# Quarters of the down weights: loads and stores moved to SyncE's queue, their sums to VectorE

## The diff under test

The loads of the quarters and the stores of their sums are issued by SyncE, between its weight loads; the four subtractions of each tile are made by VectorE, two in the even pair (at product 6) and two in the odd pair (at product 3), the last tile's in down product 0. The loads have a semaphore of their own (`quarters`). In block 3 the load of tile n-1 is issued after pair n's weight loads, once TensorE is done with tile n-2, and the sample product of tile n-1 is multiplied in pair n, one pair later than before; the last one, the copy of the partial sums and the final sample sums move some pieces into down product 0.

```diff
+        def load_quarters(k):
+            src = t["w_down"][2 * k * 128:2 * (k + 1) * 128, :].rearrange("(x p) n -> p x n", p=128)
+            sp.dma_start(wq[:, :, :].rearrange("p (x h) n -> p x (h n)", x=2), src).then_inc(quarters, 16)
+
+        def load_for_t(k):
+            if k == 0:
+                all_stored(sp, h2_stored)
+            else:
+                sp.wait_ge(wq_moved, 16 * k)
+            load_quarters(k)
+
+        def store_t(k):
+            sp.wait_ge(t_summed, 4 * k + 4)
+            sp.dma_start(t["wF"][k], wq[:, :, :]).then_inc(wq_moved, 16)
+
+        def load_for_sample(k):
+            if k == 0:
+                sp.wait_ge(d_y[Y_BUF[C12]], 64)
+            else:
+                sp.wait_ge(in_parts, k)
+            load_quarters(k)
...
+                        if b < 2 and b + n > 0:
+                            k, odd = divmod(b * NPAIRS + n - 2, 2)
+                            if odd:
+                                if k >= 0:
+                                    store_t(k)
+                            else:
+                                load_for_t(k)
+                        if b == SAMPLE_BLOCK + 1 and n:
+                            load_for_sample(n - 1)
...
+                    if r == 0 and (p, k) == (0, 3):
+                        load_for_t(DEPTH - 1)
+                    if r == 0 and (p, k) == (1, 7):
+                        store_t(DEPTH - 1)
+                    if r == ROUNDS - 1 and (p, k) == (0, 3):
+                        load_for_sample(DEPTH - 1)
...
-        def t_sum(i):
-            out, left, right = ((0, 1, 0), (1, 3, 1), (3, 3, 0), (2, 2, 3))[i]
-            return pool.tensor_tensor(wq[:, out, :], wq[:, left, :], wq[:, right, :], ALU.subtract).then_inc(t_summed, 1)
-
-        def load_quarters(k):
-            src = t["w_down"][2 * k * 128:2 * (k + 1) * 128, :].rearrange("(x p) n -> p x n", p=128)
-            pool.dma_start(wq[:, :, :].rearrange("p (x h) n -> p x (h n)", x=2), src).then_inc(wq_moved, 16)
...
-                if r == 0:
-                    t_step(g)
-                if b == SAMPLE_BLOCK + 1:
-                    if n:
-                        pool.wait_ge(in_parts, n)
-                    else:
-                        pool.wait_ge(d_y[Y_BUF[C12]], 64)
-                    load_quarters(n)
...
-            pe.wait_ge(wq_moved, 32 * DEPTH + 16 * (n + 1))
+            pe.wait_ge(quarters, 16 * (DEPTH + n + 1))
...
-                    if b == SAMPLE_BLOCK + 1 and p == 3:
-                        sample_parts(n)
+                    if b == SAMPLE_BLOCK + 1 and n and p == 3:
+                        sample_parts(n - 1)
...
-                        if r == ROUNDS - 1 and p == 0 and i in (2, 3):
-                            sample_sum(i - 2)
+                        if r == ROUNDS - 1 and p == 0 and i == 3:
+                            sample_parts(DEPTH - 1)
+                        if r == ROUNDS - 1 and p == 0 and i in (6, 7):
+                            sample_sum(i - 6)
...
-                if r == ROUNDS - 1:
-                    parts()
...
+                    if r == ROUNDS - 1 and (p, k) == (0, 5):
+                        parts()
...
+        def t_sum(k, i):
+            out, left, right = ((0, 1, 0), (1, 3, 1), (3, 3, 0), (2, 2, 3))[i]
+            dve.wait_ge(quarters, 16 * (k + 1))
+            if i:
+                dve.wait_ge(t_summed, 4 * k + i)
+            sub(wq[:, out, :], wq[:, left, :], wq[:, right, :]).then_inc(t_summed, 1)
...
+                        if b < 2 and pair < 2 * NPAIRS - 2 and p == (6, 3)[pair % 2]:
+                            for i in (2 * (pair % 2), 2 * (pair % 2) + 1):
+                                t_sum(pair // 2, i)
...
+                    if r == 0 and p == 0 and 4 <= k < 8:
+                        t_sum(DEPTH - 1, k - 4)
...
-                    if r == ROUNDS - 1 and p == 0 and k in (3, 4):
-                        sample_y(k - 3)
+                    if r == ROUNDS - 1 and p == 0 and k in (8, 10):
+                        sample_y((k - 8) // 2)
```

More of the change, by code:

```diff
@@ L2586, in ffn_parts @@
     x_loaded = [P.sem(f"f_dx{i}") for i in range(2)]
-    d_g, d_out = P.sem("f_dg"), P.sem("f_dout")
+    d_g, d_out, quarters = P.sem("f_dg"), P.sem("f_dout"), P.sem("f_quarters")
     d_x, d_y, s_stored = P.sem2("f_dres"), P.sem2("f_dy"), P.sem2("f_s_stored")
@@ L2695, in main @@
                     if p == min(T_AT) and r == 0 and k == 0:
-                        sp.wait_ge(wq_moved, 32 * DEPTH)
+                        sp.wait_ge(wq_moved, 16 * DEPTH)
                 load_raw(sp, i)
@@ L2802, in pool_part @@
             if r == 0:
-                pool.wait_ge(wq_moved, 32 * DEPTH)
+                pool.wait_ge(wq_moved, 16 * DEPTH)
             else:
@@ L2993, in parts @@
             act.wait_ge(in_parts, DEPTH)
-            act.wait_ge(made, product_end(FB * NPAIRS - 1, PRODUCTS - 1, 1))
             act.activation(parts_sb[:, :], ps[SAMPLE_BANK][:, :], ACT.Copy).then_inc(copied, 1)
```

## What the kernel has to compute

```python
D_MODEL = 1024; SEQ = 2048; DEC_BATCH = 8; DEC_SEQ = 4; FFN_HIDDEN = 2816
...
    h2 = rms_norm(x1, norm2_g) * (1.0 + scale2) + shift2
    ff = (jax.nn.silu(h2 @ w_gate.astype(f32)) * (h2 @ w_up.astype(f32))) @ w_down.astype(f32)
    y = x1 + gate2 * ff
```

## Baseline

| what | value |
|---|---|
| time, median of 3 runs | 2734.29 us (2733.14 to 2734.5) |
| profiled execution | 2731.9 us, span 2730.1 us |
| busy share of the span | PE 94%, weight load 81%, VectorE 73%, ScalarE 47%, GpSimd 19% |
| share of the chain that ended last: PE, VectorE, transfers | 59%, 8%, 4% (`f_wq` loads alone 3%) |
| 1400 to 1500 us (round 0): PE, VectorE busy, DMA share | 95.58 us, 95.81 us, 0.87 |
| 2000 to 2100 us (block 2): PE, VectorE busy, DMA share | 99.48 us, 86.99 us, 0.87 |
| 2300 to 2400 us (block 3): PE, VectorE busy, granted clock | 78.11 us, 65.72 us, 0.90 |
| PE waits from 1310 to 1800 us for VectorE's sums of products | 21.1 us, 11 waits |
| PE waits for VectorE's low parts in the down products, 1300 us to the end | 10.6 us, 3 waits, longest 8.4 us |
| `f_wq` loads, issue to landing | 4.6 us least, 7.0 us median, 19.2 us most |

### Profiler output for the unedited kernel

The page is one execution under the profiler, slowest core; times in us unless marked ns, Lnnn a source line. Parts: engine busy times, 40 slices in busy tenths (PEclk is TensorE's granted clock), DMA queues, the critical chain, the costliest instruction groups (busy, mean ns, idle before and its releaser), DMA issues.

```text
span 2730.1 us, 46745 instructions
## 1 busy us (share of the span) xinstructions
PE 2575.6 (94%) x17757; PEld 2214.9 (81%) x17757; DVE 1983.1 (73%) x3672; ACT 1285.1 (47%) x2509; POOL 507.8 (19%) x632
## 2 busy tenths in 40 slices
PE   5999999999999999998999899989999998888998
PEld 3678887777787778787999899978899997787787
DVE  6657886567767468677999999837698996665546
ACT  4221222247889465665554554535445553443443
POOL 2107787430001000000223121200000100000000
PEclk8999999999999999999999999999999999998999
DMA  9663334753433985445898789787777767766774
GB/s 331 204 191 114 128 119 136 283 175 125 127 110 120 386 320 194 156 151 166 272 312 261 225 266 294 270 273 230 237 218 231 226 195 226 228 210 230 228 225 158
DMA packets 407081, 583.52 MB, mean 214 GB/s; under 512 B 35105, under 2 KB 295969, under 8 KB 396866
## 3 DMA queue, kind: packets, MB, share of 16 engines
q1 hardware_dynamic: 380152, 428.96, 48.9%
q0 software_dynamic: 24256, 150.70, 16.4%
q10 hardware_dynamic: 2450, 0.87, 0.1%
HBM read 447.76 MB, written 199.27 MB: 237 GB/s over the span
## 4 chain that ended last, share of the span: by engine, by line
PE 59%; DVE 8%; DMA 4%; ACT 3%; issue 3%; SPq 1%; POOL 0%; DVEq 0%; ACTq 0%
PE f_ps L2860 23%; PE f_ps L2902 14%; PE c_ps_w L2165 6%; DMA f_wq<-in_w_down_dram 3%; PE a_o_ps L406 2%; PE a_s_ps L377 2%; DVE f_ws L3045 2%; PE a_t_ps L388 2%; PE c_ps_glu L2140 2%; PE b_ps_t L1787 1%; ACT a_probs L444 1%; PE a_o_ps L414 1%; PE b_ps_o L1824 1%; PE b_ps_s L1799 1%; DVE f_s L3053 1%
## 5 line engine op out<-in xcount | busy, mean ns | idle before, releaser
L2860 PEld LDWEIGHTS f_ps<-f_x,f_ws 128*128 128x128 f32 x7392 | 905.2, 191 | 52.1 <-issue 46.1
L2860 PE MATMUL f_ps<-f_x,f_ws 128*128 128x256 f32 (+1 forms) x7392 | 910.7, 286 | 35.6 <-DVE f_sl L3108 22.4
L2902 PE MATMUL f_ps<-f_ws 128*128 128x512 f32 x1848 | 422.9, 391 | 10.6 <-DVE f_ws L3045 10.6
L2902 PEld LDWEIGHTS f_ps<-f_ws 128*128 128x128 f32 x1848 | 347.9, 189 | 85.8 <-DVE f_ws L3045 11.9
L946 PE MATMUL p_out_ps<-p_w,p_hT 128*128 128x512 f32 x1620 | 380.0, 392 | 1.3 <-DVE p_qk L1222 1.1
L946 PEld LDWEIGHTS p_out_ps<-p_w,p_hT 128*128 128x128 f32 x1620 | 300.8, 188 | 73.5 <-issue 11.6
L3045 DVE TENSOR_TENSOR f_ws<-f_raw,f_ws 128x1024 fp32r<-128x1024 f32 x208 | 269.2, 1300 | 124.1 <-ACT f_ws L2961 123.8
L3045 DVE TENSOR_TENSOR f_ws<-raw,f_ws 128x1024 fp32r<-128x1024 f32 x210 | 262.9, 1257 | 115.9 <-ACT f_ws L2961 115.5
L2961 ACT ACTIVATE f_ws<-raw 128x1024 fp32r<-128x1024 f32 x210 | 220.9, 1057 | 208.5 <-PE f_ps L2902 111.2
L2961 ACT ACTIVATE f_ws<-f_raw 128x1024 fp32r<-128x1024 f32 x208 | 218.8, 1057 | 210.8 <-PE f_ps L2902 103.5
L2978 ACT ACTIVATE f_us<-f_ps 128x256 f32<-128x256 f32 (+1 forms) x264 | 100.0, 384 | 205.4 <-PE f_ps L2860 203.6
(11 more groups left out here) (381 smaller groups left out, 3769.1 us busy)
## 6 DMA issues: line engine op xcount, KB each, us to landing
scratch_aF<-f_stage SPq DMA_DIRECT2D x44, 896.0 KB, 6.6
out_dram<-in_cache_k_dram POOLq DMA_DIRECT2D x8, 4088.0 KB, 14.6
out_dram<-in_cache_v_dram POOLq DMA_DIRECT2D x8, 4088.0 KB, 14.4
raw<-in_w_gate_dram SPq DMA_DIRECT2D x88, 256.0 KB, 5.1
raw<-in_w_up_dram SPq DMA_DIRECT2D x88, 256.0 KB, 5.4
f_raw<-in_w_gate_dram SPq DMA_DIRECT2D x88, 256.0 KB, 4.7
f_raw<-in_w_up_dram SPq DMA_DIRECT2D x88, 256.0 KB, 5.3
f_wq<-in_w_down_dram POOLq DMA_DIRECT2D x22, 1024.0 KB, 7.3
```

The lines of the kernel that those rows point to most:

```text
L2860: mm = pe.matmul(ps[bank][:, 0:w], ws[s % SLOTS][:, y, j * 512 + k * 128:j * 512 + (k + 1) * 128], x_half(b, p, z)[:, k], start=(p < 3 and ...
L2902: mm = pe.matmul(ps[bank][:, :], slot[:, y, j * 128:(j + 1) * 128], slot[:, z, 512:1024], start=(p < 3 and k == 0 and x == 0), stop=(k == ...
```

## On the chip

Faster: a run takes 1.1% less time than it did.

The changed kernel takes 2703.43 us (median of 3 runs, 2699.64 to 2705.55) against 2734.29 us: a ratio of 0.9886, with a 95% interval of 0.9864 to 0.9909. It is faster by 31 us, not by the 65 us that were forecast, and outside the range of 2649 to 2692 us.

A forecast was written before the change was run, and what follows sets the result against it. The FFN was taken as bound by TensorE, with VectorE close behind in round 0. Gains of 50 us (block 3), 8 (last down products) and 7 (round 0) made 65 us, so 2669 us, 8 in 10 between 2649 and 2692.

The forecast's parts named there:

- Block 3: Round 1, block 3: TensorE's 47.6 us of stands for sample quarters go once loads are issued a pair ahead; some 50 us back.
- The few us that were held back for SyncE's own waits: Block 3: SyncE's weight loads now wait for the slot too, so of 54 us only some 50 were counted.
- Round 0: VectorE is full; moving the subtractions from GpSimd to it gives back about 11 us over eleven tiles, 7 counted.
- VectorE may now stand for a late load: Round 0: the reason given for counting only 7 of the 11 us of relief.
- The relief of VectorE: Round 0: roughly 3.5 us lost per tile beside GpSimd's subtractions, against 2.5 us per tile for VectorE's own; about 11 us.
- The last down products: At their start the sample rows' residual makes TensorE stand up to 8.4 us; later sample sums give 8 us back.
- The way to the other side: SyncE's in-order queue holds weight loads up 7.0 us in each of 22 tiles, 154 us: 2823 us; slower 0.04.

## Looking back

### Why the prediction was wrong

The main cause of the smaller gain: in the changed kernel VectorE stood seven times, 49.5 us in all, for loads of down weights that SyncE issued too late, which made blocks 0 and 1 longer by 27 to 30 us. With the load alone put ahead of the pair's weight loads in SyncE's order, VectorE stood for 7.8 us, blocks 0 and 1 fell from 507.9 to 478.2 us and the kernel took 2675.39 us, 28 us less than the changed one.

Point by point:

- **Block 3: 50 us forecast, 56.8 us measured. The size was right, the reason in part.** The step was that TensorE stands for sample quarters whose loads are put behind a cache copy and are issued in the pair that uses them. With the load issued a pair ahead on SyncE's queue the 47.6 us of waits are gone, the granted clock of the block rises from 0.92 to 1.00, and it shrinks from 288.3 to 231.5 us, 1.0 us of it by a sample product that moved out. The few us that were held back for SyncE's own waits were not needed. But not each load stood behind a copy, as the prediction had it: four of the eleven did. These landed in 17.6 to 18.7 us, the seven others in 5.3 to 5.7 us, and the four made 44.6 of the 47.6 us. And a queue without the copies did not shorten a landing: with the loads put ahead of the pair's weight loads on SyncE's queue, three in round 0 that were issued 1 to 2 us after a copy landed in 16.4 to 18.1 us, and seven that met no copy in 4.9 to 5.2 us. In block 3 the four loads beside a copy are now issued 20 us before their use, more than the 18.7 us of before; by these figures the earlier issue is what ended the waits. No run had the earlier issue alone.
- **Round 0: 7 us of gain forecast, 28.4 us of loss measured. This step failed**, twice over. First, "VectorE may now stand for a late load" was priced at 4 us (11 us of relief, of which 7 were counted), and the stands came to 49.5 us, of which 27 to 30 us showed in the time. The prediction took up how long a load needs to land, not when SyncE issues it. SyncE's queue runs in order, and the load stood behind eight weight loads and a store, each of which took 0.8 to 2.6 us to issue in the first stand; in the second one weight load alone took 7.65 us. With that and a landing of 8.5 us (median) the tile came after VectorE had reached product 6 of the same pair, where the subtractions stand in its order.
- **The relief of VectorE, the second failure, was right in busy time and wrong in kernel time.** Forecast were 38.5 us (3.5 per tile) won back from GpSimd's disturbance for 27.5 us (2.5 per tile) of new work, 11 us in all. In blocks 0 and 1 VectorE was busy for 406.5 us without any subtractions, 443.7 us with those of GpSimd and 432.7 us with its own and the loads issued earlier. So the disturbance was 37.2 us, the new work 26.2 us and the relief the 11 us of the forecast. But the blocks took 453.8, 478.2 and 478.2 us: the disturbance cost 24.3 us of time, and so did the new work. The move wins nothing, even with the loads in time. Why the 11 us bought nothing is not parted: with its own subtractions VectorE still stood for 7.8 us for `f_wq`, and waited 10.4 us for stores of staged sums where it had waited 3.5 us.
- **The last down products: 8 us of gain forecast, 3.8 us of loss measured. This step failed as well.** The step was that the sample rows' residual, 11.43 us in landing, makes VectorE and so TensorE stand for up to 8.4 us at the start of the last down products. That wait was put in the wrong round. Before the change TensorE waited for 8.4 us in the down products of round 0, for weights behind fourteen loads of x on SyncE's queue, and for only 2.2 us in those of round 1, although VectorE stood there for 9.5 us on the residual. The first wait was not touched (6.4 us after). In the last round a new stand came: the second final sample sum had moved behind piece 10, the last of down product 0, and TensorE stood for 3.40 us, until 2515.82 us, for the bank that the sum reads. With the two sums after pieces 7 and 8, in place of 8 and 10, the last stretch took 221.2 us in place of 226.5. Another 1.0 us of the loss is the sample product that came over from block 3.
- **The way to the other side**, weight loads held up on SyncE's in-order queue, was named rightly as SyncE's order, but with the wrong victim. With the subtractions left on GpSimd and SyncE issuing the same loads and stores, blocks 0 and 1 took 478.2 us against 479.5 before, so the weights were not late; VectorE's tile was. Half of the gain went, not all of it.

The Trainium skill, "Perfetto Trace Analysis", section Optimizing Scalar/DVE Operations, says that GpSimd and VectorE share a read port of SBUF, so that moving operations between the two might not help. The runs agree with that outcome: the sums cost 24.3 us of time on GpSimd, 27.5 us on VectorE when made late, and 24.3 us there when the loads were issued earlier.

The Trainium skill, "DMA: Bandwidth & Descriptors", section Issuing engines are not separate DMA queues, says that issuing from several engines only saves the sequencer's time to initiate a transfer, "which is usually small relative to the DMA itself". Here it was not small: one weight load was issued in 0.37 us, another, 3.6 us after the issue of a cache copy, in 7.65 us, half of the 15.7 us from its issue to its landing.

### What to carry to other kernels

Before a load is moved to a busy in-order queue, find the row in which it will be issued: what stands ahead of it there, how long those issues take in that stretch, and which engine will meet the wait. A wait on an idle engine (GpSimd, 149.5 us) showed no cost in the time; a third of it on an engine that is nearly full cost 27 to 30 us. Time won back on such an engine is not yet time of the kernel: 11 us less of VectorE's work bought none here. And cut a wait's total by stretch before it is counted: the longest of three waits, 8.4 of 10.6 us, lay in another round.

### What the runs showed that was not expected

- The time that SyncE needs to issue one load varied by a factor of twenty. GpSimd issued a 4 MB cache copy at 1394.21 us; three weight loads after it were still issued in 0.37 to 0.51 us each, and the fourth, at 1397.84 us, took 7.65 us. In blocks 0 and 1 seven of the eight copies before the change, and all eight after it, were followed within 12 us by one issue of 6.3 to 11.5 us on SyncE's queue. That the copy fills the transfer engines and so holds the issue up is likely, but it was only seen side by side and not tried.
- Of 49.5 us of VectorE's standing 27 to 30 us showed in the time. In part the standing took the place of other idle time: in blocks 0 and 1 VectorE waited 17.8 us for ScalarE's high parts in the changed kernel, and 34.1 us with the subtractions made later.
